# The first right rows of the last two expert matrices, loaded in pieces of uneven height

### What is the reference?

```
    comb = jnp.sum(jax.nn.one_hot(expert_ids, N_EXPERTS, dtype=f32) * gates[..., None],
                   axis=1).astype(hz.dtype)
    y = jnp.zeros_like(hz)
    for e in range(N_EXPERTS):
        he = jax.nn.silu(hz @ w_exp_gate[l, e]) * (hz @ w_exp_up[l, e])
        y = y + comb[:, e:e + 1] * (he @ w_exp_down[l, e])
    x = x + y.reshape(B, S, D_MODEL)

return rmsnorm(x, norm_final)
```

### Which lines change?

Part 1 of each of the two matrices was one transfer of 128 partitions. It is now three transfers: partitions 0 to 48, 49 to 97 and 98 to 127 (49, 49 and 30) for the first matrix, and 0 to 48, 49 to 63 and 64 to 127 (49, 15 and 64) for the second. All three count on the semaphore that the one transfer counted on, and `list_fills` raises the number that TensorE waits for. Parts 0 and 2 stay as they were, and so does the order of the parts.

```diff
--- before.py
+++ after.py
@@ -149,6 +149,8 @@
 LATE_HALVES = (range(len(MATRICES) - 8, len(MATRICES) - 4), range(len(MATRICES) - 4, len(MATRICES) - 2))
 BY_HALVES.update(*LATE_HALVES)
 
+RIGHT_PIECES = (((0, 49), (49, 98), (98, P)), ((0, 49), (49, 64), (64, P)))
+
 BY_QUARTERS = range(N_PLACES, N_PLACES + 4)
 
 
@@ -161,7 +163,9 @@
         for half in range(2):
             if split or half == 0:
                 key = (i % N_PLACES, half)
-                counts[key] = counts.get(key, 0) + (2 if i in BY_QUARTERS and half == 0 else 1)
+                last = i - (len(MATRICES) - 2)
+                pieces = 2 if i in BY_QUARTERS and half == 0 else len(RIGHT_PIECES[last]) if last >= 0 and half else 1
+                counts[key] = counts.get(key, 0) + pieces
             out[i, half] = (*key, counts[key])
     return out, counts
 
@@ -496,12 +500,15 @@
         def last_load(sp, e, part):
 
 
+
+
             place = NUMBER[LAST, e, 2] % N_PLACES
             half, ks, done = ((0, slice(0, 4), s_we[place][0]), (1, slice(0, 2), s_we[place][1]),
                               (1, slice(2, 4), s_we_last[e]))[part]
             src_ = w_exp_down[0, 2 * LAST + e, :, half * 512:(half + 1) * 512].rearrange("(p k) n -> p k n", k=4)
             dst = places[place][:, 2048 * half:2048 * half + 2048].rearrange("p (k n) -> p k n", k=4)
-            sp.dma_start(dst[:, ks, :], src_[:, ks, :]).then_inc(done, 16)
+            for lo, hi in RIGHT_PIECES[e] if part == 1 else ((0, P),):
+                sp.dma_start(dst[lo:hi, ks, :], src_[lo:hi, ks, :]).then_inc(done, 16)
 
         def wait_release(sp, i, half):
 
```

### What does the profiler show before the change?

How to read it: one execution, slowest core, us unless ns; L and a number is a source line. 1 busy time by engine, 2 the same in 40 slices (tenths; PEclk the granted TensorE clock), 3 DMA queues, 4 the chain that set the end, 5 groups by cost and what they waited for, 6 DMA issues and landing times.

```text
span 705.1 us, 8977 instructions
## 1 busy us (share of the span) xinstructions
PE 557.6 (79%) x3759; PEld 346.1 (49%) x3759; DVE 221.9 (31%) x537; ACT 82.2 (12%) x186; POOL 8.0 (1%) x19
## 2 busy tenths in 40 slices
PE   5999999999999999994764947559485593856884
PEld 5875558888998885441322413224141240413422
DVE  2367347858646662220202102020120210202011
ACT  2122213101012031000000000000000000001012
POOL 0000000000000000000000000000000000000000
PEclk9999999999999999997968879687797887978799
DMA  8998251420854898999999999999999999999994
GB/s 291 387 387 232 70 180 63 148 88 1 327 224 160 364 371 317 427 428 429 429 421 427 429 430 427 427 425 428 428 428 426 429 429 427 426 429 424 420 408 183
DMA packets 39789, 239.61 MB, mean 340 GB/s; under 512 B 4815, under 2 KB 7236, under 8 KB 26820
## 3 DMA queue, kind: packets, MB, share of 16 engines
q1 hardware_dynamic: 38316, 237.51, 82.8%
q10 hardware_dynamic: 1432, 1.51, 1.0%
HBM read 237.76 MB, written 1.25 MB: 339 GB/s over the span
## 4 chain that ended last, share of the span: by engine, by line
PE 58%; DMA 36%; SPq 3%; DVE 2%; issue 1%; ACT 0%; DVEq 0%; POOL 0%; ACTq 0%
DMA arena<-in_w_exp_up_dram 23%; DMA ring<-in_w_exp_up_dram 11%; PE bank L735 11%; PE bank L1619 9%; PE bank L1389 8%; PE bank L716 5%; PE bank L794 4%; PE bank L1403 4%; PE bank L1615 4%; SPq L504 3%; PE bank L1377 2%; PE bank L1463 2%; PE bank L773 2%; DMA arena<-in_w_exp_down_dram 2%; PE bank L1672 1%; PE bank L1652 1%
## 5 line engine op out<-in xcount | busy, mean ns | idle before, releaser
L735 PE MATMUL bank<-ring,arena 128*32 128x512 f32 x608 | 139.5, 695 | 63.0 <-DMA arena<-in_w_exp_up_dram 41.0
L735 PE MATMUL bank<-arena 128*32 128x512 f32 x416 | 123.0, 723 | 62.0 <-DMA ring<-in_w_exp_up_dram 42.1
L1068 DVE TENSOR_TENSOR arena<-bank,arena 128x256 f32<-128x256 f32 x32 | 13.6, 425 | 330.6 <-PE bank L716 330.6
L735 PEld LDWEIGHTS bank<-ring,arena 128*32 128x32 f32 x608 | 34.7, 126 | 109.4 <-issue 109.4
L735 PEld LDWEIGHTS bank<-arena 128*32 128x32 f32 x416 | 30.1, 130 | 114.6 <-issue 112.1
L716 PEld LDWEIGHTS bank<-arena 128*128 128x128 f32 x512 | 58.5, 192 | 14.1 <-issue 13.4
L716 PE MATMUL bank<-arena 128*128 128x64 f32 x512 | 61.0, 277 | 0.0
L1389 PE MATMUL bank<-arena,ring 128*128 128x256 f32 x256 | 56.5, 379 | 0.0
L1389 PEld LDWEIGHTS bank<-arena,ring 128*128 128x128 f32 x256 | 48.2, 190 | 7.4 <-issue 1.1
L1619 PE MATMUL bank<-ring,arena 128*128 128x256 f32 x192 | 42.9, 380 | 0.2 <-DVE arena L2021 0.2
L794 PE MATMUL bank<-arena 128*32 128x512 f32 x256 | 40.2, 595 | 0.0
(11 more groups left out here) (228 smaller groups left out, 532.4 us busy)
## 6 DMA issues: line engine op xcount, KB each, us to landing
ring<-in_w_exp_up_dram SPq DMA_DIRECT2D x17, 2048.0 KB, 39.1
ring<-in_w_exp_gate_dram SPq DMA_DIRECT2D x15, 2048.0 KB, 35.3
arena<-in_w_exp_gate_dram SPq DMA_DIRECT2D x13, 2048.0 KB, 34.7
ring<-in_w_exp_down_dram SPq DMA_DIRECT2D x13, 2048.0 KB, 30.8
arena<-in_w_exp_down_dram SPq DMA_DIRECT2D x13, 2048.0 KB, 30.3
arena<-in_w_exp_up_dram SPq DMA_DIRECT2D x12, 2048.0 KB, 39.0
ring<-in_w_in_dram SPq DMA_DIRECT2D x5, 2048.0 KB, 16.4
arena<-in_w_exp_down_dram SPq DMA_DIRECT2D x7, 1024.0 KB, 22.6
```

Source lines behind the costliest of these rows:

```text
L735: mm = nc.tensor.matmul(bank[6][32 * j:32 * j + 32, :], xe[:, k, SLOTS * e:SLOTS * (e + 1)], w[j][:, (k % 4) * 512:(k % 4 + 1) * 512], sta ...
```

### How fast was the old version?

| | us |
|---|---|
| time, median of 3 runs | 707.08 (706.42 to 707.23) |
| the profiled execution's own time | 706.95 |
| its span in the trace | 705.1 |
| TensorE (PE) busy | 557.6 (79%) |
| VectorE (DVE) busy | 221.9 (31%) |
| ScalarE (ACT) busy | 82.2 (12%) |
| chain that ended last: PE | 58% |
| chain that ended last: DMA | 36% |
| moved by DMA | 239.61 MB, mean 340 GB/s |

### What did the forecast say?

The prediction took the kernel to be bound by its weight stream where the change acts. The last landing would come 1.4 us earlier, of which 1.0 counts at the last combine, giving 706.1 us, range 705.1 to 708.3.

### Did it help?

Run time went up by 0.77%.

The changed kernel takes 713.16 us (median of 5, 710.96 to 714.16) against 707.08 (706.12 to 707.94): 1.0077 times as long, interval 1.0064 to 1.009, about 6 us slower. The profiled execution took 712.99 us, with a span of 711.1 against 705.1.

The account below looks back on a forecast made before the run.

Parts of the forecast that it names:

- What bounds the end: At the kernel's end, TensorE waits three times on the weight stream, for the last pair's matrices; last transfer landing at 695.73.
- a bound of 1.8 us to gain: End of the weight stream: remaining work levelled over sixteen engines would end at 693.3 instead of about 695.1.
- The way to the other side: Part 1's pieces load engines already late: last rows land 1.8 us later, kernel 708.9 us; slower was given 0.17.
- the left product would hold part 1 back: TensorE: first right rows unusable before the left product ends at 692.58, so their matmuls gain only 0.7 us.
- VectorE's product would then set the last combine: Kernel's end: VectorE's 1.29 us product moves by 0.7 us and sets the combine, 697.51 to about 696.5, gaining 1.0.
- The issues: SyncE: four added issues cost about 1.3 us each at most, 5 us of 11.16 before the landing, staying hidden.
- The rule on the number of engines: DMA transfers use as many engines, 16 at most, as divide their outermost size, the lowest-numbered ones.

### Why was the prediction wrong?

The prediction was 706.1 us, a gain of 1.0, with a range of 705.1 to 708.3. Measured were 713.16 us against 707.08, a ratio of 1.0077 (1.0064 to 1.009), some 6 us slower.

The main cause: pieces of 49, 30, 15 and 64 contiguous partitions confine the DMA engines' writes to parts of the on-chip memory, and the packets of all transfers in flight slow down while they last. Packets of 2 KB took 145 ns in the median where they took 86, and the DMA engines, busy all the time (1.09 and 1.08 from 690 to 692), moved 219 and 168 GB/s instead of over 360 at full share. Cutting the same transfers into two contiguous halves of 64 partitions took 711.98 us against 708.02 (packets 141 ns); cutting them into two halves of every second partition, with the same bytes, packets and issues, took 707.89 (packets 86 ns). When six pieces of 48, 48, 32 and 48, 16, 64 partitions were read from HBM beside the unchanged loads, but written back to HBM, packets stayed at 84 ns: the reads are not the cause.

- What bounds the end was read rightly. The last landing moved from 695.73 to 701.72, 5.99 us, and the span grew by 6.0.
- The step that failed: I took a packet's time as given, some 26 GB/s an engine, and let only the number of packets on each engine change. From the engines' busy share at the end (0.73 falling to 0.04 from 691 to 696) I worked out a bound of 1.8 us to gain and took 1.4 of it at the landing. The packet's time is what changed, 145 ns for 86, and it set most of the loss. With even heights of 48, 48, 32 and 48, 16, 64, where every engine gets equal bytes, the kernel still took 712.26 us against 707.48.
- The way to the other side had the same fault: it put the slow case at 708.9 us, by 48 KB more on engines already late. The measured slowdown is over three times that 1.8 us, and it reached transfers that the change does not touch: the left halves, cut as before, came 3.06 us later. That slow case in itself is small: 24 packets more on seven engines, from HBM to HBM, cost 0.6 us in the median (ratio 1.001, 0.9997 to 1.0023). In the traced execution the last landing came 1.7 us later, counted from the start of the last 4 MB, nearly the 1.9 us that 24 packets last; whether those engines had idle time to use stays open.
- That the left product would hold part 1 back, for a gain of only 0.7 us there, and that VectorE's product would then set the last combine, did not come into play in the changed kernel: the left product ended at 697.17, 2.07 us before the matmuls of part 1 could begin. The second half of it was seen elsewhere: with two contiguous halves, where TensorE ran at a granted clock of 0.50 from 694 to 699, the last combine waited 0.80 us for VectorE's product.
- The issues were over-priced and harmless, as forecast. Four further ones added 1.85 us to SyncE's time where I allowed 5, and four further transfers of full height left the kernel at 707.38 us against 707.48.
- The rule on the number of engines, which the prediction took from the Trainium skill, "DMA: Bandwidth & Descriptors", holds here: 35 more completion packets, 7 + 7 + 15 and 7 + 15 + 16 instead of 16 and 16. The error was to think of bytes on engines only, and not of where the engines write. The Trainium skill, "SBUF — State Buffer", section "Door 1: The DMA port swizzle", has eight of sixteen write ports behind partitions 0 to 63 and the other eight behind 64 to 127; its half of 436 GB/s is an estimate of 218, and with contiguous halves the stream ran at 231. That it is these ports that the writes wait for, no trace here shows; the runs show that the stretch of partitions matters.

Left open in part: how much of the 6 us the uneven numbers of packets add to the slow ones. By the medians, equal bytes in nearly the same pieces cost 4.8 us, and the intervals (1.0064 to 1.009, 1.0044 to 1.0084) overlap. The landings in the traces say more, if only from one execution each. From the first packet of the last 4 MB (the three parts of both matrices) to the last landing it took 13.53 us before, 20.01 in the changed kernel and 18.55 with the even heights: 5.02 us of the delay come with equal bytes, and the uneven heights add 1.46. With even heights TensorE, at a granted clock of 0.50 from 697 to 702, then began the last rows' product 1.67 us after their landing (701.89, 703.56), where the changed kernel began it after 0.14, so the two medians look closer than the two streams are. In the changed kernel thirteen of the sixteen engines had ended by 698.26 and the last at 701.72; the last packets, from 698 to 701, ran at their usual 84 to 85 ns while only some three engines were busy, so a few engines did end late. Whether from their own greater number or from having been slowed more, no run tells apart.

### What carries over to other kernels?

Before shifting bytes between DMA engines by the height of a transfer, ask where each engine then writes: a transfer of a contiguous part of the partitions can cost the whole stream its rate, the neighbouring transfers included, while the same bytes cut by row or by every second partition cost nothing here. In a profile, set the DMA share beside GB/s: a low share with a low rate is idle engines, which levelling might use (no run here levelled them); a full share with a low rate is slow packets, which it can't. An idle share in the tail is a bound on a gain only for as long as the packets keep their speed.

### What did the runs show of the hardware?

- The slowdown is in each packet's own record, up to a median of 194 ns from 691 to 692 in the changed kernel, over twice the 85 ns of the same stretch before. Even the 4-byte completion packets of that stretch took 24 ns instead of 9.
- The same rows read in pieces of 48, 48, 32 and 48, 16, 64 partitions, but written to HBM, kept 84 ns, where the same pieces written on chip had 142 ns, so the effect belongs to writes on chip.
- A later landing can cost TensorE a second time. Here the left product, 32 matmuls, took 3.46 us instead of 1.93 after a wait of 4.02 us: the granted clock from 694 to 696 was 0.50, its lower level of 1.2 GHz, and 1.00, 2.4 GHz, in the kernel before. In the changed kernel it was hidden, as part 1 came later still. With the pieces read but written to HBM it was not: after a wait of 3.19 us, at a granted clock of 0.55 from 695 to 700, two products took 1.94 and 1.93 us instead of 1.07 each.
